# VectorE's weighing of an expert batch moved ahead of all dots of the next batch, and ScalarE's gelu moved in between a step's dense units

## The edit

VectorE calls `weigh(n - 1)` at the start of step n, ahead of both pairs of dots. ScalarE, in the steps before the last group of tiles, takes the gelu of batch n when the units in front of it add up to at least 8.0 us of TensorE work by the program's cost table, and behind all units when they don't. In the last group the gelu is already ahead of the units, and stays there.

```diff
+GELU_BEHIND = 8.0
 VECTOR_SETS = ((), (0,), (0, 2), (0, 1, 2))
...
+def gelu_behind(units):
+
+    work = 0.0
+    for n, u in enumerate(units):
+        if work >= GELU_BEHIND:
+            return n
+        work += costs(u)[0]
+    return len(units)
...
                     make_diag(n)
                 if ahead:
                     expert(n)
-                for u in units:
+                behind = gelu_behind(units) if n is not None and not ahead else None
+                for k, u in enumerate(units):
+                    if k == behind:
+                        expert(n)
                     if u[0] in DO:
                         DO[u[0]](*u[1:])
-                if n is not None and not ahead:
+                if behind == len(units):
                     expert(n)
...
             def expert(n):
                 b = batch_in_tile(n) if n < TOTAL else None
+                if n:
+                    weigh(n - 1)
                 if b == 0:
                     start_tile(tile_of(n))
                 if n < TOTAL:
                     dot(n, (0, 1))
-                if n:
-                    weigh(n - 1)
                 if n == TOTAL:
                     take_sum(PTILES)
                     finish(PTILES)
```

## The computation

```python
g = jax.nn.softmax(cv, axis=-1)                     # weights of the chosen experts e
a = jax.nn.gelu(jnp.einsum('td,thkd->thk', xb, pu[e]), approximate=False)
return jnp.einsum('thk,thkd->td', g.astype(xb.dtype) * a, pv[e])
```

## Baseline

| | before |
|---|---|
| time, median of three | 3352.51 us |
| profiled execution | 3348.95 us, span 3347.2 us |
| TensorE (PE) busy | 2811.6 us, 84% |
| VectorE (DVE) busy | 2494.7 us, 75% |
| GpSimd (POOL) busy | 2115.5 us, 63% |
| ScalarE (ACT) busy | 710.4 us, 21% |
| moved by DMA | 1317.05 MB, mean 393 GB/s |
| mean granted TensorE clock | 0.918 of full speed |

### Its profile

One profiled execution on the slowest core, in us unless ns is written; L12 is line 12 of the kernel. 1 busy time (PEld: TensorE's weight loads), 2 busy tenths in 40 slices (PEclk: granted clock), 3 DMA queues, 4 the chain that ended last, 5 costly groups with the idle time before them and its releaser, 6 DMA issues.

```text
span 3347.2 us, 31012 instructions
## 1 busy us (share of the span) xinstructions
PE 2811.6 (84%) x9130; PEld 1578.3 (47%) x9130; DVE 2494.7 (75%) x5837; ACT 710.4 (21%) x1825; POOL 2115.5 (63%) x2128
## 2 busy tenths in 40 slices
PE   8998998898998888889887788868887777777865
PEld 6875785555554444435444455523443233333320
DVE  2188876799888888678787877767877667777764
ACT  2132211232311102231221111111211212122111
POOL 0055555567776666666676666667667777777775
PEclk9999999999999998989987799989998889988888
DMA  8899999999999999999999999999999999999997
GB/s 307 316 358 370 371 410 386 406 400 407 363 407 410 411 405 403 405 387 409 408 393 409 409 411 410 409 405 397 399 405 399 410 409 409 408 393 409 397 405 314
DMA packets 374295, 1317.05 MB, mean 393 GB/s; under 512 B 37984, under 2 KB 42848, under 8 KB 374112
## 3 DMA queue, kind: packets, MB, share of 16 engines
q0 software_dynamic: 304608, 1108.41, 84.0%
q1 hardware_dynamic: 69520, 206.66, 16.0%
HBM read 1303.64 MB, written 12.26 MB: 393 GB/s over the span
## 4 chain that ended last, share of the span: by engine, by line
POOL 29%; PE 23%; DMA 20%; issue 15%; DVE 11%; ACT 2%; DVEq 0%; POOLq 0%; SPq 0%; ACTq 0%
POOL u_ring_sb L2018 15%; POOL v_ring_sb L2030 14%; DMA v_ring_sb<-peer_v,i_all_sb 14%; PE ps L1312 9%; DVE u_ring_sb L1919 5%; PE ps L1212 4%; DMA u_ring_sb<-peer_u,i_all_sb 3%; PE ps L1217 2%; DVE h_buf_sb L1933 2%; PE ps L977 2%; PE ps L1227 1%; PE ps L995 1%; PE ps L1253 1%; DMA v_ring_sb<-peer_v,i_packed_sb 1%; ACT area_sb L1395 1%
## 5 line engine op out<-in xcount | busy, mean ns | idle before, releaser
L1312 PE MATMUL ps<-v_ring_sb,diag_sb 128*128 128x512 f32 x2708 | 1404.6, 671 | 418.2 <-DMA v_ring_sb<-peer_v,i_all_sb 369.0
L2018 POOL DMA_INDIRECT u_ring_sb<-peer_u,i_all_sb x1024 | 1029.1, 1005 | 737.0 <-DVE u_ring_sb L1919 312.8
L1919 DVE SCALAR_TENSOR_TENSOR u_ring_sb<-u_ring_sb,ps 128x1024 f32<-128x1024 f32 x1056 | 1252.2, 1217 | 247.5 <-DMA u_ring_sb<-peer_u,i_all_sb 213.1
L2030 POOL DMA_INDIRECT v_ring_sb<-peer_v,i_all_sb x1024 | 1017.2, 993 | 430.9 <-issue 277.4
L1312 PEld LDWEIGHTS ps<-v_ring_sb,diag_sb 128*128 128x128 f32 x2708 | 564.2, 215 | 1167.8 <-issue 653.9
L1933 DVE SCALAR_TENSOR_TENSOR h_buf_sb<-v_ring_sb,c_sb,h_buf_sb 128x1024 f32<-128x1024 f32 x347 | 446.1, 1286 | 272.7 <-DMA v_ring_sb<-peer_v,i_all_sb 250.1
L1540 ACT ACTIVATE diag_sb<-ident_sb,c_sb 128x128 f32<-128x128 f32 x677 | 225.8, 392 | 1423.8 <-DVE c_sb L1929 1408.4
L1212 PE MATMUL ps<-xnT_sb,w_ring_sb 128*128 128x256 f32 (+3 forms) x1280 | 327.3, 409 | 0.0
L1212 PEld LDWEIGHTS ps<-xnT_sb,w_ring_sb 128*128 128x128 f32 x1280 | 233.3, 190 | 96.3 <-issue 24.3
L1253 PE MATMUL ps<-xnT_sb,w_ring_sb 128*128 128x256 f32 (+3 forms) x896 | 220.7, 405 | 4.4 <-DMA w_ring_sb<-w_q 4.4
L1253 PEld LDWEIGHTS ps<-xnT_sb,w_ring_sb 128*128 128x128 f32 x896 | 161.4, 192 | 66.1 <-issue 10.0
(11 more groups left out here) (272 smaller groups left out, 2092.1 us busy)
## 6 DMA issues: line engine op xcount, KB each, us to landing
w_ring_sb<-w_d SPq DMA_DIRECT2D x40, 1536.0 KB, 10.7
w_ring_sb<-w_q SPq DMA_DIRECT2D x14, 2048.0 KB, 20.1
w_ring_sb<-w_b SPq DMA_DIRECT2D x11, 2048.0 KB, 15.4
u_ring_sb<-peer_u,i_all_sb POOLq DMA_INDIRECT x1024, 14.0
v_ring_sb<-peer_v,i_all_sb POOLq DMA_INDIRECT x1024, 14.1
w_ring_sb<-w_out SPq DMA_DIRECT2D x6, 2048.0 KB, 21.2
feats_sb<-x SPq DMA_DIRECT2D x12, 512.0 KB, 13.5
u_ring_sb<-w_d SPq DMA_DIRECT2D x4, 1536.0 KB, 11.4
```

The costliest lines, as they stand in the source:

```text
L1312: last = mm(ps[0:M, half, :], diag[:, n % 2, j, 0:M], v_ring[:, n % 2, j, half * 512:(half + 1) * 512], start=opens, stop=closes)
L1919: V.add(v.scalar_tensor_tensor(u, u, 1.0, n2_cur[:, :], ALU.mult, ALU.mult, accum_out=act4[:, n % 2, j:j + 1]), dots, NB * n + j + 1)
L2018: g.indirect_dma_start(u_ring[:, n % 2, j, :], None, t["peer_u"], index(n, j)).then_inc(u_in[n % 2][j], 16)
L2030: g.indirect_dma_start(v_ring[:, n % 2, j, :], None, t["peer_v"], index(n, j)).then_inc(v_in[n % 2][j], 16)
```

## Forecast, written ahead of the run

The prediction took the DMA engines to bound the kernel; a few us gained from earlier weights and a few us lost back through u summed to about -3 us, giving 3349 us, range 3322 to 3370.

## On the chip

The edit hardly moved the run time (+0.26%).

The changed kernel takes 3360.23 us (median of 14 runs, 3356.22 to 3373.75) against 3351.98 us for the kernel before in 14 runs on the same chips (3349.38 to 3355.94). The ratio is 1.0026, with a 95% interval from 1.0019 to 1.0033: slower by about 8 us. The profiled executions have spans of 3358.1 and 3347.2 us, so the two traces lie 10.9 us apart, 2.7 us more than the medians; distances read from them are those of one execution each.

The account below looks back on a forecast made before the run.

Parts of the forecast that it names:

- the transfers bound the kernel: Where the change acts, the DMA engines bound the gathers, with a share of 0.99 to 1.02 from 300 to 3200 us.
- the earlier gelu gives almost nothing: On ScalarE, 21% busy, taking the gelu earlier was claimed to give almost nothing by itself.
- the other outcome: Slower by over 0.2%, chance 0.28; strongest way: VectorE holds all dots behind v rows that land late.
- each cycle from one weighing to the next holds the same instructions: On VectorE, the change was claimed to add no work: four dots and the same weighing, only their order turned.
- are freed when they were: The last two u slots of a batch were claimed to be freed no later than before, the first two later.
- The forecast's own example: A step near 2000 us: first pair of dots done at about 2010.4 in place of 2002.5, the second still there.
- 0.2 us of delay for GpSimd's four gathers: Where GpSimd waited for the second pair of dots, its four gather issues were claimed to end only some 0.2 us later.
- nine transfers in flight cover it: Some nine gathers of 1.24 us, estimated from the spacing, were claimed still under way, covering the delay of GpSimd's issues.
- VectorE as next to the transfers: VectorE was named next busiest after the DMA engines, 352 of 400 us, only early, from 600 to 1000 us.
- The size of the other side: VectorE's 154 waits times 2.3 us is 354 us; with a tenth not absorbed by transfers in flight, about 3388 us.
- The gain that was forecast: Earlier weights let ScalarE make diagonals and TensorE take its rows earlier, v slots freed a little earlier: a few us.

## Looking back

### Why the prediction was wrong

The forecast was 3349 us, 3322 to 3370, with no change and a slight gain as the two likeliest outcomes. The kernel got slower by 8 us, ratio 1.0026 (1.0019 to 1.0033).

**The main cause.** The 8 us come from the order on VectorE, in one prompt tile. VectorE now adds its rows of v ahead of all four dots of the next batch, in place of between the two pairs. When the weighing comes late, nothing fills the wait, and the rows of v stand between its end and the first dots. The first slots of u are freed that much later, GpSimd can't gather, and where few transfers are in flight they run short. In step 99, behind a late gelu, GpSimd waited 4.77 us for the first two dots where it had not waited before, and the DMA share fell to 0.62 for 5 us; that place and one around steps 117 to 119 (share 0.78) hold the growth in the traces.

Runs show it. With the order alone and the gelu where it was the kernel took 3361.22 us against 3351.49 us. With the new order in steps 96 to 127 alone it took 3359.77 us, 8.3 us above before; with it in all other 232 steps and not in these it took 3353.27 us against 3352.3 us (ratio 1.0003, 0.9994 to 1.0012). With the weights made ahead of the dots but the v rows added between them, as before, it took 3351.17 us against 3351.49 us. With the new order in four steps of the tile, step 99 among them, it took 3356.41 us against 3352.3 us (ratio 1.0012, 1.0003 to 1.0021). That the thin transfers of steps 99 and 117 to 119 make the loss is read from the traces; no run turned the order in one of them alone.

**Where the prediction was right.** It held that the transfers bound the kernel and that a turned order costs nothing there. In a stretch of 22 steps at 410 GB/s the two kernels take 264.60 us each, though VectorE waits for v rows 115 us longer over the kernel (365.0 against 250.1 us), and even a wait of 8.44 us for a late row left the DMA share at 1.03. It also held that the earlier gelu gives almost nothing: alone it took 3352.23 us against 3351.49 us, ratio 0.9995 (0.9986 to 1.0004). And its words for the other outcome, that VectorE holds all dots behind late rows of v, come near to what happened: all dots stood behind the rows of v. But where the time was lost the rows weren't late; the gelu in step 99 and VectorE itself in step 117 were.

**The step that failed: "each cycle from one weighing to the next holds the same instructions", and the last two slots "are freed when they were".** This is true only while no wait ends between. The two dots that used to stand ahead of the weighing filled a wait; now nothing does. In step 99, behind a late gelu, VectorE idled 4.01 us and had the last dot done 5.2 us after the gelu came; with the change it idled 7.03 us and was done 7.5 us after. So the last pair, too, was 2.3 us later against the event, not only the first. The forecast's own example shows it: the first pair of dots was put at 2010.4 us, behind a v row, and the second "still there", but two more dots end at 2012.7 us. Its 0.2 us of delay for GpSimd's four gathers came from this step of the sum. In the traces the last u gather of batch 101, which reuses the slots of batch 99, was issued 10.7 us later than before, that of batch 100 8.2 us: 2.5 us were added. GpSimd had waited 4.77 us for the first pair where it had not waited at all.

**The second one: nine transfers in flight cover it.** The forecast estimated the number from the spacing of gathers, with a step near 2000 us as its example, where the transfers run at 404 to 410 GB/s, and took it for the whole kernel. Near 2000 us the trace has 10 or 11 under way. In step 99 it has some 7 when the late gelu comes, and after the change about 4, then 1 or so. The transfers were thin there already before the change (DMA share 0.87 to 0.90 behind the stall), because a ScalarE unit had waited for TensorE and had held the gelu back. The change took the share to 0.62 for 5 us. A mean share of 1.02 for 500 us, as the views of long stretches show it, hides 10 us in which the transfers run short, and 8 us of 3350 is the size in question. (The forecast also named VectorE as next to the transfers, with 352 of 400 us from 600 to 1000 us; TensorE is busy for 368.58 us there. Nothing in the sum hangs on it.)

**The size of the other side was off as well.** It was put at 3388 us: 154 waits of VectorE for v rows times 2.3 us, a tenth of that not absorbed. The waits did grow, by 115 us, but 103 us of that are waits for u that have gone: a wait counts only where it reaches the transfers, and the few that do made 8 us.

**The gain that was forecast isn't seen.** Making the weights ahead of the dots shortens TensorE's wait for diagonals from 33.7 to 22.5 us and GpSimd's wait for free v slots from 141.6 to 104.0 us. In the run that makes the weights early and has the rows back between the dots, TensorE waits only 12.1 us for diagonals (GpSimd's wait for v slots is back at 143.9 us), and nothing came of it that can be measured (ratio 0.9995, 0.9986 to 1.0004).

**What stays open.** The loss around steps 117 to 119 is read from the traces and wasn't tried alone. That the gap of the transfers would close with a third batch of u slots was not tried. The 6.6 us by which the changed kernel is already behind at step 95 aren't a loss of their own by the runs: with the new order everywhere but in the tile the profiled kernel was 5.6 us behind at step 95 as well, made up 1.8 us in the tile and ended 4.3 us behind as profiled, while its median is 1 us above before. The interval of that run (up to 0.12%) leaves room for up to 4 us of loss outside the tile; more than that is ruled out, less isn't.

### What to carry to other kernels

An engine that frees the buffers for a transfer-bound loop should do first what frees a buffer and is ready, and put instructions that may wait behind it. Turning the order around an instruction that waits isn't neutral, though each cycle holds the same work: ask what fills the wait, and how much is owed when it ends. And cut the DMA share into stretches of single steps where another engine is late; the mean over hundreds of us says where a delay is free, not where it costs. Two traces are best laid over each other by what the bottleneck does, here the landings: by the engine whose order was turned, a delay that the transfers never feel looks like a loss.

### What the runs showed of the hardware

GpSimd's indirect gathers of 512 KB start 1.24 us apart (0.94 busy and 0.30 between them), which is 423 GB/s at most. They land 1.28 us apart where nothing else is moved (in the kernel before at 1445.83, 1447.11, 1448.39 and 1449.67 us), which is 410 GB/s, and 410 GB/s is also what all queues together move in the long stretches. In steps 123 to 144 the gathers are 353 GB/s of it, so GpSimd has time to spare there and the transfers have none. Time lost before such a stretch isn't made good in it: steps 123 to 144 took 264.60 us in both kernels, one of them 14.6 us late at their start and still 14.5 us late at their end. A load of ScalarE's function tables took 1.28 us each time it went between square root, exponential and gelu.
